# Expert weight parts are issued in another order and place: none at the mixer's end, three more places, and nine extra products behind the mixer's last output product

## The chip, the core and the metric

The kernel runs on one core of a Trainium2 chip. The engines of that core are TensorE (PE in the rows, PEld for its weight loads), VectorE (DVE), ScalarE (ACT), GpSimd (POOL) and SyncE (SP), which issues nearly all transfers. The metric is the device time of one execution in microseconds (us); lower is better.

## The reference, cut to what matters

Two blocks work on 256 tokens of width 1024, in float32. The first is a two-layer trunk. The second, where the change lies, is a mixer (attention and a recurrence, then an output product) followed by a mixture of 32 experts, of which each token uses two:

```python
x = x + jnp.concatenate([att, lru_out], axis=-1) @ w_out[l]      # the mixer's output product
h2 = rmsnorm(x, ffn_norm[l]).reshape(b * s, d)
y = hierarchical_moe(h2, ...)       # softmax over 4 groups, top 1; softmax over its 8 experts, top 2
x = x + y.reshape(b, s, d)
return rmsnorm(x, final_norm)

# inside hierarchical_moe, per group g:
hg = silu(einsum('nd,edf->nef', t, w_gate[g])) * einsum('nd,edf->nef', t, w_up[g])
y = y + einsum('nef,efd->nd', hg * combine[:, g, :, None], w_down[g])
```

All 32 experts' weights are read, 3 MiB each.

## The kernel before

The program is a row of blocks, one for each trunk layer, one for the mixer (`mixer`) and one for the experts (`experts`). Each engine has its own instruction list in each block, and all five meet at a barrier at a block's end (the branch at L1575 is the one behind the mixer); the next block's lists begin when the last engine has come to it.

**Expert weights.** An expert's weights come in three parts of 1 MiB (128 x 2048 float32): two with gate and up, one with down. `ExpertWeights` (the object `EW`) has a list `order` of all 96 parts in the order in which TensorE reads them, and 15 places in SBUF: six of its own (`expert_parts`), the four slots of the weight ring (`weight_ring`), and five that lie over the mixer's split operands (`expert_parts_behind`, over `x_h_hi` and others). Part n goes to place n mod 15. SP issues each part's transfer (L2058); from part 15 on, it first waits until TensorE has read the part that had the place. SP issues parts 0 to 5 within the mixer, 6 to 9 behind the last readers of the ring, and 10 to 14 when the mixer's last output product is ready. All that is still in the mixer's block. In the experts' block it issues the final norm's weights and then parts 15 to 95.

**Steps of the experts' block** (`main_rounds`, experts in pairs, 16 pairs): `turnx` (16 transposes of the rows, L2161, in four groups that use two PSUM banks in turn; VectorE scales each group into `hT`, L2355), `route` (32 passes, L2168), `rank`, which begins with `keep_busy`: six products whose result nothing reads (L267, 12 passes) while VectorE chooses the experts; then the first `gather`, and for each pair n `gu` (reads four parts, L2239), `turnh`, `down` (reads two parts, L2263) and `scatter` (L2283). Pairs 0 and 1 also have the `place` and `spread` steps between them, which copy all tokens' rows by expert into `XC` (`e_gathered`); from pair 2 on GpSimd cuts each pair's rows out of `XC`. So the reads of parts go: gu 0 parts 0 to 3, gu 1 parts 4 to 7, down 0 parts 8 and 9, and from there gu n four, down n-1 two.

The mixer's constants `par` (`mixer_params`) hold, among others, the selector `M_SEL` and the gate weights `M_WA` and `M_WX`, which only the mixer reads.

Of the kernel before, what the change touches and what calls it, by code (L numbers as in the profile page):

```python
# [36 lines left out]
NHALF = 4  # L37
# [22 lines left out]


M_ID, M_TRI, M_ONES, M_IOTA, M_CAUSAL, M_SEL = 0, 128, 256, 384, 896, 1024
M_EPS = M_SEL + 1024
M_ONE = M_EPS + 1
M_GI = M_EPS + 2
M_NORM1, M_NORM2 = M_GI + 8, M_GI + 16
# [2 lines left out]
M_BR = M_BF + 1  # L69
M_WF = M_BR + 36  # L70
M_WR = M_WF + 64
M_WA = M_WR + 288
M_WX = M_WA + 512
M_SLOT = M_WX + 512
M_W = M_SLOT + 1
M_TOK = 256
F_ID, F_ST, F_NORM1, F_W = 0, 128, 136, 144
# [2 lines left out]
PART = ESLOT // 3  # L80
OWN_PARTS = 6
# [1485 lines left out]
def mixer(nc, io, W, EW, jobs, sig, par, xlat, fixed):  # L1567
# [7 lines left out]
    with ExitStack() as ctx:  # L1575
# [42 lines left out]
        def _(pe):  # L1618
# [12 lines left out]
            for kind, i in steps:  # L1631
# [81 lines left out]
                elif kind == "ri":  # L1713
                    pe.wait_ge(*sig.conv.at(i + 1))
                    acc = PT.open(pe, J("ri", i))
                    for n, w in enumerate((M_WA, M_WX)):
                        last = pe.matmul(acc[:, n * T:(n + 1) * T], par[:, w + i * P:w + (i + 1) * P], Y[:, i, :],
                                         start=True, stop=True)
                    last.then_inc(*PT.done())
                elif kind == "cum":  # L1720
                    pe.wait_ge(*sig.cum.at(1))
                    for n in range(4):
                        acc = PT.open(pe, J("cb", n))
                        for h in (2 * n, 2 * n + 1):
                            last = pe.matmul(acc[:, (h % 2) * T:(h % 2 + 1) * T],
                                             par[0:8, M_SEL + h * P:M_SEL + (h + 1) * P], CUM[0:8, :],
                                             start=True, stop=True)
                        last.then_inc(*PT.done())
                elif kind == "score":
                    j, t = units[i]  # L1730
                    n = P * (t + 1)
                    if i == 0:
                        pe.wait_ge(*PJ.evacuated(J("q", 3)))
                        pe.wait_ge(*PJ.evacuated(J("k", 3)))
                        for x in range(2, 4):
                            pe.wait_ge(*PT.evacuated(J("cb", x)))
                    acc = [PS.open(pe, J("score", i, u)) for u in range(2)]
                    for u in range(2):
                        pe.matmul(acc[u][:, 0:n], Q[64 * u:64 * u + 64, j, t * P:(t + 1) * P], K[64 * u:64 * u + 64, j, 0:n],
                                  start=True, stop=False)  # L1740
                    for u in range(2):
                        h = 2 * j + u
                        decay = CB[:, 1:3, h, :] if t else CB[:, 0, h, :]
                        pe.matmul(acc[u][:, 0:n], ident, decay, start=False, stop=True).then_inc(*PS.done())
                elif kind == "turn":
                    for u in range(2):
                        pe.wait_ge(*PS.evacuated(J("score", i, u)))
                        acc = PT.open(pe, J("turn", i, u))
                        for b in range(units[i][1] + 1):
                            last = pe.transpose(acc[:, b * P:(b + 1) * P], PR[:, i % 2, u, b * P:(b + 1) * P], ident)  # L1750
                        last.then_inc(*PT.done())
                elif kind == "pv":
                    j, t = units[i]
                    if i == 0:
                        pe.wait_ge(*PJ.evacuated(J("v", 0)))
                        pe.wait_ge(*PJ.evacuated(J("v", 1)))
                    acc = PJ.open(pe, J("pv", i))
                    for u in range(2):
                        pe.wait_ge(*PT.evacuated(J("turn", i, u)))
                        c = (2 * j + u) * 64  # L1760
                        for b in range(t + 1):
                            last = pe.matmul(acc[64 * u:64 * u + 64, 0:P], V[:, b, c:c + 64],
                                             PTB[:, i % 2, u, b * P:(b + 1) * P], start=(b == 0), stop=(b == t))
                    pe.wait_ge(*sig.inverse.at(i + 1))
                    for u in range(2):
                        last = pe.matmul(acc[64 * u:64 * u + 64, P:2 * P], inverse[:, i % 4, u:u + 1].to_broadcast([P, 64]), ident,
                                         start=True, stop=True)
                    last.then_inc(*PJ.done())

        @block.scalar  # L1770
        def _(act):
# [190 lines left out]
        @block.sync  # L1962
        def _(sp):

            for a, b in ((0, P), (M_EPS, M_WF)):
                sp.dma_start(par[:, a:b], io["mixer_params"][:, a:b]).then_inc(*sig.small_in.dma())
            for a, b in ((P, M_EPS), (M_WF, M_W)):
                sp.dma_start(par[:, a:b], io["mixer_params"][:, a:b]).then_inc(*sig.par_in.dma())
            W.issue(sp, len(STREAM) - 4)
            EW.issue(sp, 3)  # L1970
            W.issue(sp, len(STREAM) - 2)
            EW.issue(sp, OWN_PARTS)
            W.issue(sp, len(STREAM))
            EW.issue_behind_stream(sp, W)
            sp.wait_ge(*PS.ready(J("out", 1, 1)))
            EW.issue(sp, OWN_PARTS + NHALF + LENT_PARTS)

# [45 lines left out]
class ExpertWeights:  # L2025
# [4 lines left out]
    def __init__(self, ctx, nc, dram, ring):  # L2030
# [9 lines left out]
        self.ring_slots = [HALF_OF[f"x.wo{h}", half] % NHALF for h, half in ((0, 1), (0, 0), (1, 1), (1, 0))]  # L2040
        self.place += [flat[:, n * PART:(n + 1) * PART] for n in self.ring_slots]
        self.place += [behind[:, n] for n in range(LENT_PARTS)]
        self.landed = [ctx.enter_context(nc.semaphore(f"expert_part{i}_landed")) for i in range(len(self.place))]
        self.used = Signal(ctx, nc, "experts_used")
        self.order = [(2 * n + u, part) for kind, n in MAIN_STEPS + OVER_STEPS if kind in ("gu", "down")
                      for u, part in (((0, 0), (0, 1), (1, 0), (1, 1)) if kind == "gu" else ((0, 2), (1, 2)))]
        self.index = {x: n for n, x in enumerate(self.order)}
        self.last_reader = {}
        self.issued = 0

    def issue(self, sp, upto):

        for n in range(self.issued, upto):
            place = n % len(self.place)
            if n >= len(self.place):
                sp.wait_ge(*self.last_reader[n - len(self.place)])
            i, part = self.order[n]
            sp.dma_start(self.place[place], self.dram[i % (G * E), :, part * PART:(part + 1) * PART])\  # L2058
                .then_inc(self.landed[place], 16)
        self.issued = upto  # L2060

    def issue_behind_stream(self, sp, W):

        for n, slot in enumerate(self.ring_slots):
            last = max(m for m in range(len(STREAM)) if m % NHALF == slot)
            sp.wait_ge(*W.last_reader[last])
            self.issue(sp, OWN_PARTS + n + 1)

    def take(self, pe, i, part):

        n = self.index[i, part]
        pe.wait_ge(self.landed[n % len(self.place)], 16 * (n // len(self.place) + 1))
        raw = self.place[n % len(self.place)]
        return raw.rearrange("p (k c) -> p k c", c=D if part == 2 else 2 * FF)

    def last_read(self, i, part, wait):
# [3 lines left out]
def experts(nc, io, out, EW, jobs, sig, par, xlat, store):  # L2080
# [7 lines left out]
    with ExitStack() as ctx:  # L2088
# [33 lines left out]
        WT = sb("place_weight", [P, 2, 2, G * E])  # L2122
        XC = sb("gathered", [P, KT, PLACES + CAP])
        XG = XC[:].rearrange("p k s -> p (k s)")[:, 0:2 * KT * 4 * CAP].rearrange("p (q k s) -> p q k s", q=2, k=KT)
        with nc.sbuf_tensor("e_select", [P, 2, 2, E * CAP], F32R) as SEL:
            pass
        XW = sb("windows", [P, WINDOWS, KT, 2 * CAP])
# [440 lines left out]

        @block.gpsimd
        def _(pool):  # L2570
            pool.memset(XC[:, :, PLACES:], 0.0)
            pool.wait_ge(*sig.first_place.at(1))
            for kind, n in main_work:
                if kind == "window":
                    pool.wait_ge(*PT.ready(J("gu", n - WINDOWS)))
                    if n == 2:
                        for k in (6, 7):
                            pool.wait_ge(*PT.evacuated(J("place", k)))
                    for u in range(2):
                        first = pool.value_load(OFFI[0:1, 2 * n + u:2 * n + u + 1], min_val=0, max_val=PLACES)  # L2580
                        last = pool.tensor_copy(window(n)[:, :, u * CAP:(u + 1) * CAP], XC[:, :, bass.ds(first, CAP)])
                    last.then_inc(*sig.window.one())
# [30 lines left out]

        @block.sync
        def _(sp):
            sp.dma_start(fin[:], io["final_norm"].partition_broadcast(P)).then_inc(*sig.fin_in.dma())
            EW.issue(sp, 6 * PAIRS)
            final_stores(sp, 0)
            sp.wait_ge(*sig.over_flag.at(1))
            with sp.register("sp_over") as r:  # L2620
                sp.reg_load(r, FLAGI[0:1, 0:1])
                with sp.If_ne(r, 0):
                    sp.wait_ge(*store.at(16 * len(stores)))
                    EW.issue(sp, 6 * ROUNDS * PAIRS)
                    final_stores(sp, 1)
                    sp.wait_ge(*store.at(32 * len(stores)))
            sp.wait_ge(*store.at(16 * len(stores)))
# [192 lines left out]
```

## Time and profile before

| | |
|---|---|
| runs | 1317.44, 1316.17, 1313.63 us, median 1316.17 |
| the profiled execution's own time | 1310.89 us, span 1309.1 us |
| mean granted clock of TensorE | 0.987 |
| busy in the span | PE 97%, DVE 52%, ACT 44%, POOL 6% |
| traffic | 239.19 MB by DMA |
| transfers of expert parts | 96 of 1024.0 KB: 42 to `expert_parts`, 24 to `weight_ring`, 30 to `expert_parts_behind` |

The profile is of one execution. Its span is cut in time from the first instruction, and rows give start and duration in it. A share of busy time is a mean over stages with different limits, so the rows further down are of two stretches: the passage from the mixer to the experts, and the experts' end.

### The profile page before, as it was taken

How to read it: one execution, taken by the hardware profiler on the slowest of the kernel's cores; microseconds unless marked ns; L12 is line 12 of the kernel's file. 1: busy time of each engine (PE TensorE's matmuls, PEld its weight loads, DVE VectorE, ACT ScalarE, POOL GpSimd, SP SyncE). 2: the span in 40 equal slices, each digit the busy share in tenths (PEclk: the TensorE clock that was granted, in tenths of full speed). 3: DMA queues.
4: the chain of work that ended last, by engine and by line, in shares of the span. 5: the costliest groups of instructions: out<-in, count | busy, mean ns of one | idle time of the engine just before them, and what ended most of it. 6: DMA issues, size and time to landing. Idle time of an engine off the chain costs nothing. (4 is left out here: it accounts for less than half of the span.)

```text
span 1309.1 us, 19317 instructions
## 1 busy us (share of the span) xinstructions
PE 1263.6 (97%) x7782; PEld 965.9 (74%) x7782; DVE 675.4 (52%) x1243; ACT 571.9 (44%) x924; POOL 84.4 (6%) x117
## 2 busy tenths in 40 slices
PE   6999999999999999998999999999998989999996
PEld 2767778776778888878977888998787765555553
DVE  2313765485544344456576776757735555323223
ACT  2447434554682232327675557644456521111112
POOL 0000011141000000000000231000000001010100
PEclk9999999999999999999999999999989989999998
DMA  9624022224522152223432231355355358999994
GB/s 384 234 98 159 33 97 98 97 97 165 223 97 97 65 193 97 97 97 141 161 129 97 98 130 66 137 218 193 120 223 228 119 214 325 422 421 420 420 421 181
DMA packets 34656, 239.19 MB, mean 183 GB/s; under 512 B 4480, under 2 KB 4736, under 8 KB 6656
## 3 DMA queue, kind: packets, MB, share of 16 engines
q1 hardware_dynamic: 34560, 237.88, 46.9%
q8 instruction: 65, 1.06, 0.3%
q14 instruction: 31, 0.25, 0.1%
HBM read 236.81 MB, written 1.05 MB: 182 GB/s over the span
## 5 line engine op out<-in xcount | busy, mean ns | idle before, releaser
L241 DVE TENSOR_TENSOR pieces_lo<-weight_ring,pieces_hi 128x1024 fp32r<-128x1024 f32 x156 | 192.3, 1237 | 239.4 <-ACT pieces_hi L233 238.9
L259 PE MATMUL proj<-h_hi,pieces_hi 128*128 128x512 f32 (+1 forms) x800 | 283.6, 355 | 2.8 <-PEq L562 1.7
L261 PE MATMUL proj<-h_hi,pieces_lo 128*128 128x512 f32 (+1 forms) x800 | 276.0, 345 | 0.0
L260 PE MATMUL proj<-h_lo,pieces_hi 128*128 128x512 f32 (+1 forms) x800 | 274.9, 344 | 0.0
L233 ACT ACTIVATE pieces_hi<-weight_ring 128x1024 fp32r<-128x1024 f32 x156 | 163.4, 1053 | 140.2 <-PE score L261 96.6
L259 PEld LDWEIGHTS proj<-h_hi,pieces_hi 128*128 128x128 f32 x800 | 151.0, 189 | 30.1 <-issue 10.7
L260 PEld LDWEIGHTS proj<-h_lo,pieces_hi 128*128 128x128 f32 x800 | 151.4, 189 | 21.4 <-issue 2.2
L261 PEld LDWEIGHTS proj<-h_hi,pieces_lo 128*128 128x128 f32 x800 | 150.9, 189 | 19.6
L259 PE MATMUL score<-l_y_hi,pieces_hi 128*128 128x512 f32 (+1 forms) x192 | 65.2, 340 | 0.9 <-DVE l_merged L1441 0.7
L259 PE MATMUL proj<-pieces_hi,h_hi 128*128 128x512 f32 x160 | 65.1, 407 | 0.0
L261 PE MATMUL score<-l_y_hi,pieces_lo 128*128 128x512 f32 (+1 forms) x192 | 65.0, 338 | 0.0
L260 PE MATMUL score<-l_y_lo,pieces_hi 128*128 128x512 f32 (+1 forms) x192 | 64.9, 338 | 0.0
L260 PE MATMUL proj<-pieces_lo,h_hi 128*128 128x512 f32 x160 | 63.4, 396 | 0.0
L261 PE MATMUL proj<-pieces_hi,h_lo 128*128 128x512 f32 x160 | 63.4, 396 | 0.0
L2527 DVE SCALAR_TENSOR_TENSOR e_out_lo<-score,e_slot_weight,e_out_hi 128x512 fp32r<-128x512 f32 x32 | 23.9, 750 | 72.7 <-ACT e_out_hi L2331 72.7
L1491 POOL TENSOR_TENSOR l_decayed<-l_b_fwd 128x256 f32<-128x256 f32 (+1 forms) x28 | 17.3, 617 | 645.8 <-PE turn L870 558.4
L2331 ACT ACTIVATE e_out_hi<-score,e_slot_weight 128x512 fp32r<-128x512 f32 x32 | 21.9, 687 | 73.7 <-PE score L2263 70.9
L2239 PE MATMUL turn<-expert_parts,e_windows 128*64 128x256 f32 x448 | 50.6, 381 | 1.8 <-DVE e_windows L2516 0.8
L2310 ACT ACTIVATE e_silu<-turn 128x256 f32<-128x256 f32 x16 | 6.1, 383 | 98.9 <-PE turn L2239 98.9
L2239 PEld LDWEIGHTS turn<-expert_parts,e_windows 128*64 128x64 f32 x448 | 32.5, 137 | 17.5 <-issue 1.8
L1870 DVE TENSOR_TENSOR x_pieces_lo<-weight_ring,x_pieces_hi 128x1024 fp32r<-128x1024 f32 x24 | 29.1, 1221 | 28.0 <-ACT x_pieces_hi L1784 28.0
L1157 ACT ACTIVATE l_decayed<-l_decayed 128x512 f32<-128x512 f32 (+1 forms) x56 | 26.1, 517 | 34.9 <-DVE l_decayed L1370 34.7
(513 smaller groups left out, 2279.4 us busy)
## 6 DMA issues: line engine op xcount, KB each, us to landing
weight_ring<-in_stream SPq DMA_DIRECT2D x110, 1024.0 KB, 4.9
expert_parts<-in_experts SPq DMA_DIRECT2D x42, 1024.0 KB, 16.5
expert_parts_behind<-in_experts SPq DMA_DIRECT2D x30, 1024.0 KB, 16.6
weight_ring<-in_experts SPq DMA_DIRECT2D x24, 1024.0 KB, 15.0
l_rows<-in_rows SPq DMA_DIRECT2D x2, 768.0 KB, 16.3
l_y_attn<-in_ada_first SPq DMA_DIRECT2D x1, 1024.0 KB, 5.1
l_y_gla<-in_ada_first SPq DMA_DIRECT2D x1, 1024.0 KB, 7.2
l_y_sgu<-in_ada_first SPq DMA_DIRECT2D x1, 1024.0 KB, 8.1
```

The lines of the kernel that those rows point to most:

```text
L233: act.activation(self.part(self.hi_ring[:, n % NPIECE, :], kind), self.raw(slot, c, kind), ACT.Copy)\
L241: eng.tensor_tensor(self.part(self.lo_ring[:, n % NPIECE, :], kind), self.raw(slot, c, kind), self.part(self.hi_ring[:, n % NPIECE, :], ki ...
L259: pe.matmul(out, sh, mh, start=start, stop=False)
L260: pe.matmul(out, sh, ml, start=False, stop=False)
L261: return pe.matmul(out, sl, mh, start=False, stop=stop)
L1157: act.activation(x[:, i % 2, T0:], x[:, i % 2, T0:], ACT.Exp, scale=1 / 16).then_inc(*done.one())
L1491: pool.tensor_tensor(k[:, :, 0, :], f[:, :, 0, h - 1:h].to_broadcast(n), f[:, :, 0, :], ALU.subtract)
L1870: dve.tensor_tensor(split_piece(lo_ring, *i), raw, split_piece(hi_ring, *i).bitcast(F32), ALU.subtract)\
L2239: last = pe.matmul(acc[64 * f:64 * f + 64, u * 256:(u + 1) * 256], rows[:, k, :], w[:, n, f * 256:(f + 1) * 256], start=(k == 0), stop=(k ...
L2310: act.activation(HS[:], gate, ACT.Silu).then_inc(*sig.silu_g.one())
L2331: act.activation(OUT_H[:, i % 2, h * 512:(h + 1) * 512], PS.tile(J("out", i, h))[:, :], ACT.Copy, scale=slot_weight(i)).then_inc(*sig.out_ ...
L2527: dve.scalar_tensor_tensor(OUT_L[:, i % 2, c], PS.tile(J("out", i, h))[:, :], slot_weight(i), OUT_H[:, i % 2, c].bitcast(F32), ALU.mult, A ...
```

## The change

No part is issued at the mixer's end any more. Three places are added: one over `M_SEL`, `M_WA` and `M_WX`, which are moved next to each other in `par`, and two over the front of `XC`. Parts 0 and 1 go to the two places in `XC`, each of which is used once, and are issued first in the experts' block. Parts 2 to 17 take the other 16 places, and from part 18 on part n takes the place of part n-16. GpSimd's clearing of the end of `XC` now waits for gu 0. On TensorE nine products of 256 columns on `x_h_hi`, whose results nothing reads, follow the mixer's last output product.

```diff
-M_EPS = M_SEL + 1024
+M_WA = M_SEL + 1024
+M_WX = M_WA + 512
+M_EPS = M_WX + 512
...
-M_WA = M_WR + 288
-M_WX = M_WA + 512
-M_SLOT = M_WX + 512
+M_SLOT = M_WR + 288
...
+            for u in range(2):
+                pe.wait_ge(*PT.evacuated(J("turn", 7, u)))
+            keep_busy(pe, PT.tile(J("turn", 7, 0)), HH[:, 0, :], T, 9)
...
-            EW.issue(sp, 3)
+            EW.issue(sp, range(2, 5))
             W.issue(sp, len(STREAM) - 2)
-            EW.issue(sp, OWN_PARTS)
+            EW.issue(sp, range(5, 2 + OWN_PARTS))
             W.issue(sp, len(STREAM))
             EW.issue_behind_stream(sp, W)
-            sp.wait_ge(*PS.ready(J("out", 1, 1)))
-            EW.issue(sp, OWN_PARTS + NHALF + LENT_PARTS)
...
+        self.at_start = len(self.place)
+        self.count_places = self.at_start + 3
...
+        for n in range(len(self.order)):
+            if n < 2:
+                place = self.at_start + 1 + n
+            elif n < 2 + self.at_start + 1:
+                place = n - 2
+            else:
+                place = self.place_of[n - self.at_start - 1]
+            self.loads.append(self.place_of.count(place) + 1)
+            self.place_of.append(place)
...
+            if self.loads[n] > 1:
+                sp.wait_ge(*self.last_reader[n - self.at_start - 1])
...
+        once = XC[:].rearrange("p k s -> p (k s)")
+        EW.lend(par[:, M_SEL:M_SEL + PART], once[:, 0:PART], once[:, PART:2 * PART])
...
         def _(pool):
+            pool.wait_ge(*PT.ready(J("gu", 0)))
             pool.memset(XC[:, :, PLACES:], 0.0)
...
         def _(sp):
+            EW.issue(sp, (0, 1))
             sp.dma_start(fin[:], io["final_norm"].partition_broadcast(P)).then_inc(*sig.fin_in.dma())
-            EW.issue(sp, 6 * PAIRS)
+            EW.issue(sp, range(2 + OWN_PARTS + NHALF, 6 * PAIRS))
```

On SP, around the barrier behind the mixer, the instructions stood so before (the output is written first, then the input; `L1575` is the end of the mixer's block):

```order
L2058 DMA weight_ring<-in_experts 128x2048 [waits x_piece_lo] x4
L2058 DMA expert_parts_behind<-in_experts 128x2048 [waits score_ready]
L2058 DMA expert_parts_behind<-in_experts 128x2048 x4
L1575 UNCONDITIONAL_BRANCH
L2614 UNCONDITIONAL_BRANCH [waits barrier_Pool_Activation_PE_DVE_SP_release]
L2616 DMA e_final_norm<-in_final_norm 128x1024
L2058 DMA expert_parts<-in_experts 128x2048 [waits experts_used] x3
L2058 DMA expert_parts<-in_experts 128x2048 [waits turn_ready]
```

And so they stand now:

```order
L2075 DMA weight_ring<-in_experts 128x2048 [waits x_piece_lo] x4
L1575 UNCONDITIONAL_BRANCH
L2633 UNCONDITIONAL_BRANCH [waits barrier_Pool_Activation_PE_DVE_SP_release]
L2075 DMA e_gathered<-in_experts 128x2048 x2
L2636 DMA e_final_norm<-in_final_norm 128x1024
L2075 DMA expert_parts_behind<-in_experts 128x2048 x5
L2075 DMA mixer_params<-in_experts 128x2048
L2075 DMA expert_parts<-in_experts 128x2048 [waits experts_used]
L2075 DMA expert_parts<-in_experts 128x2048 [waits turn_ready]
```

The five issues have moved from ahead of the barrier to behind it, with two parts ahead of them and one behind. Of the four issues that wait for reads of gu 0 (three for `experts_used`, one for `turn_ready`) two are left, for its third and its fourth part.

On TensorE, at the same place, the end of the mixer's list and the first transposes of `turnx` stand so now; the two rows of L267 are new:

```order
L261 MATMUL score<-x_pieces_hi,x_h_lo 128x512
L267 MATMUL turn<-x_h_hi 128x256 [waits turn0_evacuated,turn1_evacuated]
L267 MATMUL turn<-x_h_hi 128x256 x8
L1575 UNCONDITIONAL_BRANCH
L2556 UNCONDITIONAL_BRANCH [waits barrier_Pool_Activation_PE_DVE_SP_release]
L2179 MATMUL turn<-mixer_params,x_latent 128x128 [waits turn1_evacuated]
L2179 MATMUL turn<-mixer_params,x_latent 128x128 x3
```

The nine products stand ahead of the barrier, behind the last product whose result VectorE waits for.

## Rows read from the trace of the kernel before

**Rows 1.** Chain of work that ended last: start us, us, what.
```profile
1056.29 4.03 PE turn L2168 x32
1060.32 6.60 PE score L267 x12
...
1258.23 27.39 DMA expert_parts<-in_experts
```

**Rows 2.** Timeline of SP ahead of the barrier: start us, us, instruction, count.
```profile
1049.73 2.41 SPq L2058 DMA_DIRECT2D expert_parts_behind<-in_experts  x5
```

**Rows 3.** Timelines of PE and DVE there; in brackets idle before, releaser.
```profile
1052.59 3.70 PE L2161 MATMUL turn<-mixer_params,x_latent 128*128 128x128 f32 x16 [2.89 <-PEq L1575]
...
1049.74 0.69 DVE L1960 TENSOR_TENSOR x_latent<-x_latent,score 128x512 f32<-128x512 f32 x1 [0.67 <-PE score L261]
```

**Rows 4.** Stretches of 1 us: length, busy PE PEld DVE ACT POOL, clock, DMA share, GB/s.
```profile
1053.00:1054.00 1.00, 1.00 (x7) 1.00 (x5) 0.40 (x1) 0.97 (x3) 0.07 (x1) 0.50 1.07 451
1058.00:1059.00 1.00, 1.00 (x11) 1.00 (x10) 0.69 (x1) 1.00 (x2) 0.00 (x0) 1.00 0.99 418
1060.00:1061.00 1.00, 1.00 (x3) 0.60 (x3) 0.57 (x3) 0.61 (x1) 0.00 (x0) 0.50 1.06 451
1063.00:1064.00 1.00, 1.00 (x4) 0.47 (x3) 0.83 (x6) 0.00 (x0) 0.00 (x0) 1.00 0.97 389
```

**Rows 5.** Timelines of PEld and DVE from `turnx` to `rank`.
```profile
1061.12 0.34 PEld L267 LDWEIGHTS score<-x_latent 128*128 128x128 f32 x1 [0.52 <-issue]
1061.97 0.34 PEld L267 LDWEIGHTS score<-x_latent 128*128 128x128 f32 x1 [0.52 <-issue]
1064.18 0.19 PEld L267 LDWEIGHTS score<-x_latent 128*128 128x128 f32 x1 [0.24 <-issue]
1064.61 0.19 PEld L267 LDWEIGHTS score<-x_latent 128*128 128x128 f32 x1 [0.24 <-issue]
...
1053.60 0.69 DVE L2355 TENSOR_TENSOR e_hT<-turn,mixer_params 128x512 f32<-128x512 f32 x1 [3.18 <-PE turn L2161]
1060.36 0.26 DVE L2360 SCALAR_TENSOR_TENSOR e_logits<-turn,e_stats,mixer_params 128x36 f32<-128x36 f32 x1 [0.60 <-PE turn L2168]
1064.83 0.29 DVE L2379 TENSOR_TENSOR e_chosen<-e_t,e_group_one_hot 128x32 f32<-128x32 f32 x2
```

**Rows 6.** PE timeline: two neighbouring products of 256 columns, then gu 0.
```profile
1069.87 0.28 PE L2204 MATMUL turn<-e_select_first,e_rows_hi 128*128 128x256 f32 x1
1069.99 0.28 PE L2204 MATMUL turn<-e_select_first,e_rows_lo 128*128 128x256 f32 x1
...
1074.29 7.13 PE L2239 MATMUL turn<-expert_parts,e_windows 128*64 128x256 f32 x64 [0.83 <-DVE e_windows L2516]
```

**Rows 7.** SP timeline, issues of parts 23 and 24; L2058's times to landing.
```profile
1103.82 0.80 SPq L2058 DMA_DIRECT2D weight_ring<-in_experts  x2
DMA to landing us min/median/max: 4.7/16.2/30.5
```

**Rows 8.** Stretches of 5 us in the experts, columns as in rows 4.
```profile
1070.00:1075.00 5.00, 4.17 (x37) 3.83 (x37) 3.51 (x9) 0.00 (x0) 0.00 (x0) 1.00 0.00 0
1100.00:1105.00 5.00, 5.00 (x29) 1.90 (x30) 3.21 (x8) 1.93 (x4) 2.67 (x4) 1.00 0.27 79
1130.00:1135.00 5.00, 5.00 (x46) 3.28 (x47) 2.55 (x8) 0.93 (x2) 0.00 (x0) 1.00 1.01 421
```

**Rows 9.** PE timeline, the three waits for transfers at the end.
```profile
1270.94 3.65 PE L2263 MATMUL score<-expert_parts_behind,e_hidden_t 128*64 128x512 f32 x16 [0.79 <-DMA expert_parts_behind<-in_experts]
1280.68 1.95 PE L2239 MATMUL turn<-expert_parts,e_windows 128*64 128x256 f32 x16 [0.38 <-DMA expert_parts<-in_experts]
1285.87 3.65 PE L2263 MATMUL score<-expert_parts,e_hidden_t 128*64 128x512 f32 x16 [1.19 <-DMA expert_parts<-in_experts]
```

**Rows 10.** POOL timeline: the clearing of `e_gathered` and the first copies.
```profile
1052.55 0.52 POOL L2571 MEMSET e_gathered<- 128x512 f32 x1 [258.69 <-POOLq L1575]
1100.05 2.79 POOL L2581 COPY e_windows<-e_gathered 128x512 f32 x4 [46.98 <-ACT e_places_spread L2322]
```

More of the change, by code:

```diff
@@ L2042, in __init__ @@
         self.place += [behind[:, n] for n in range(LENT_PARTS)]
-        self.landed = [ctx.enter_context(nc.semaphore(f"expert_part{i}_landed")) for i in range(len(self.place))]
+        self.at_start = len(self.place)
+        self.count_places = self.at_start + 3
+        self.landed = [ctx.enter_context(nc.semaphore(f"expert_part{i}_landed")) for i in range(self.count_places)]
         self.used = Signal(ctx, nc, "experts_used")
@@ L2048, in __init__, with lend, issue @@
         self.last_reader = {}
[L2049 to L2056, printed above, removed]
+        self.place_of, self.loads = [], []
+        for n in range(len(self.order)):
[7 more added lines that the diff above has]
+            self.place_of.append(place)
+    def lend(self, *places):
+        self.place += places
+        assert len(self.place) == self.count_places
+    def issue(self, sp, parts):
+        for n in parts:
+            place = self.place_of[n]
+            if self.loads[n] > 1:
+                sp.wait_ge(*self.last_reader[n - self.at_start - 1])
             i, part = self.order[n]
@@ L2059, in issue @@
                 .then_inc(self.landed[place], 16)
-        self.issued = upto
     def issue_behind_stream(self, sp, W):
@@ L2066, in issue_behind_stream @@
             sp.wait_ge(*W.last_reader[last])
-            self.issue(sp, OWN_PARTS + n + 1)
+            self.issue(sp, [2 + OWN_PARTS + n])
     def take(self, pe, i, part):
         n = self.index[i, part]
-        pe.wait_ge(self.landed[n % len(self.place)], 16 * (n // len(self.place) + 1))
-        raw = self.place[n % len(self.place)]
+        pe.wait_ge(self.landed[self.place_of[n]], 16 * self.loads[n])
+        raw = self.place[self.place_of[n]]
         return raw.rearrange("p (k c) -> p k c", c=D if part == 2 else 2 * FF)
@@ L2623, in _ @@
                     sp.wait_ge(*store.at(16 * len(stores)))
-                    EW.issue(sp, 6 * ROUNDS * PAIRS)
+                    EW.issue(sp, range(6 * PAIRS, 6 * ROUNDS * PAIRS))
                     final_stores(sp, 1)
```

## The prediction

> **What bounds the kernel now.** I began with the chain of work that ended last, followed back from its end. Its last transfer was issued at about 1258.2 and took 27.39 us to land [rows 1], though a part lands in as little as 4.7 us [rows 7]: it stood in a queue some ten parts deep. Three times near the end TensorE waits for such a part, 0.79, 0.38 and 1.19 us [rows 9], 2.36 us together. Ahead of that transfer the chain is TensorE's own work all the way back to the passage from the mixer to the experts. So the tail has two runners, TensorE and the transfers, and they are nearly level: whoever speeds up the transfers alone wins at most 2.36 us, whoever speeds up TensorE alone runs into the transfers. Both get faster only if the start of both moves.
>
> Then I read the timelines at the passage. TensorE stands still for 2.89 us and starts again at 1052.59 [rows 3], so its last product was over at 1049.70. VectorE's last addition ends at 1049.74 + 0.69 = 1050.43 [rows 3]. SP issues its five parts until 1049.73 + 2.41 = 1052.14 [rows 2]. The next block begins 0.45 us after that, so SP is the last to reach the barrier.
>
> Then the clock, in stretches of 1 us: half speed (1.2 GHz, written 0.50) in the transposes behind the pause, full (2.4 GHz) in the routing products at 1058, half again at 1060, full at 1063 [rows 4]. The first fall comes behind a pause, the second behind routing products of only 36 columns, 4.03 us of them [rows 1], with no pause before it.
>
> Last, the transfers: none run from 1070 to 1075, few from 1100 to 1105, and without a break at 421 GB/s later [rows 8]. One part of 1 MiB takes 1.0486 MB / 421 GB/s = 2.49 us. The break ends when SP issues parts 23 and 24, at 1103.82 [rows 7]; they wait for the reads of down 0.
>
> **The change, part by part.** Call S the start of gu 0, 1074.29 before [rows 6].
>
> *A, the barrier.* SP no longer issues anything there. Two come into question as the last to arrive. VectorE is done at 1050.43. TensorE's nine products of 256 columns follow each other by 0.12 us (1069.99 - 1069.87 [rows 6]), so they end at about 1049.70 + 9 x 0.12 = 1050.78. With the 0.45 us, the next block starts at 1051.2 instead of 1052.59: 1.4 us earlier. Bounds: with VectorE last, 1050.88, a gain of 1.7; if each of the nine took its whole 0.28 us [rows 6], they would end at 1052.22 and nothing would be gained. I take 1.4, since products without a wait between them are spaced as in the row. They wait for two banks of the mixer's last attention unit, which were emptied long before, as the output product follows that.
>
> *B, the transposes.* With the nine products the pause shrinks from 2.89 us to about 0.4. I expect the first fall of the clock to go. The 16 transposes then don't take 3.70 us [rows 3]. Half would be 1.85, but there are two banks: the first group of four is ready after about 0.5 us (1053.60 - 1052.59 = 1.01 at half speed [rows 3, 5]), VectorE takes 0.69 for each group [rows 5], and the third and fourth group each wait for a bank. By that, PE is through after 0.5 + 2 x 0.69 + 0.5 = 2.4 us, a gain of 1.3. Bounds 0 (the clock falls all the same) and 1.3. I take 1.0, since a fall may only move a little.
>
> The Trainium skill, "TensorE: Matmul & The Clock Gate", Part 4 (PE-mode transpose), speaks against B: transposes do not count as TensorE's work as products do, and the full clock does not come on in them. By that rule the nine products would be followed by a stretch that lets the clock fall anyway. This trace speaks otherwise: nothing but transposes ran on TensorE from 1052.59 to 1056.29, and the clock came back to full behind them.
>
> *C, the six products of rank.* They are 12 passes and take 6.60 us [rows 1]. At half speed the passes start 0.85 us apart, at full speed 0.43 [rows 5]; all at full would be 5.2 us, a gain of 1.4. VectorE does not need longer: from the last logits at 1060.36 to the end of the choice at 1064.83 + 0.29 = 1065.12 it takes 4.76 us [rows 5], so TensorE is what is waited for. But the second fall has no pause ahead of it, and the routing products are the same, so some fall will probably come again, here or within them. Bounds: -0.4 (it covers more of the six) and 1.4. I take 0.7.
>
> S moves by A + B + C = 1.4 + 1.0 + 0.7 = 3.1 us, to 1071.2; bounds 1.0 and 4.4. Behind rank the clock was full already and nothing there changes, so the steps up to down 0 and gu 2 move by the same.
>
> *D, the transfers.* Three places more sounds like three parts ahead, 7.5 us. It is one. The transfers stand still before gu 0 whether 15 or 18 parts are in SBUF, so what counts is how many can be issued when places come free. Once gu 0 has read its four parts, that was 15 + 4 = 19; now it is 18 + 2 = 20, because the two places in `XC` are not used again. The part issued behind down 0's first read was part 23 and is now part 24. So the stream that runs without a break starts 3.1 us earlier and has one part less to bring, 2.49 us: it ends 5.6 us earlier. Against TensorE it gains 2.49, a little more than the 2.36 us of waits; all three waits go, and TensorE is 3.1 + 2.36 = 5.5 us earlier at the end. Bounds of D: 0 and 2.36.
>
> *Covered.* Parts 0 and 1 are now issued at about 1051.2 and land at 1056 and 1058.4 (4.7 us for the first, then one part's time); gu 0 needs them at 1071.2, so 13 us cover them. The other six with the final norm's weights follow by about 1075; of these the first two are read by gu 2, the others later still, and gu 2 starts behind down 0, past 1100. POOL's clearing (0.52 us) moves behind gu 0, which ends at 1074.29 + 7.13 = 1081.4 before; POOL's first copy comes at 1100.05 [rows 6, 10], so 18 us cover it, and without them it would cost its 0.52. The constants come in the same number of bytes.
>
> *Sum.* 1310.89 - 5.5 = 1305.4 us against the profiled execution. That one lies 5.3 us below the median of the runs, 1316.17, so for the median I predict 1316.17 - 5.5 = 1310.7 us (-0.42%).
>
> **The rivals.**
> 1. *The clock stays as it was* (B and C nothing). For: the second fall had no pause ahead of it, and 0.4 us of pause remain. Against: rows 4 show the full clock up to the long pause. Then 1.4 + 2.36 = 3.8 us: 1312.4. By the rule of the Trainium skill on transposes it would come to this too.
> 2. *The transfers give nothing back* (D nothing). The margin of one part over the waits is 2.49 - 2.36 = 0.13 us, and one late packet per part would eat it. For: that narrowness. Against: the stream runs at an even 421 GB/s. Then only S counts: 3.1 us, 1313.1. With the clock unmoved as well, 1.4 us, 1314.8.
> 3. *Slower: gu 0 waits for parts 0 and 1.* They are the first things TensorE needs and are now issued last of the early ones. If the eight early parts shared the transfer engines rather than coming one after another, they would all land near 1075: S would be 1075 instead of 1071.2, and the sum 5.5 - 3.8 = 1.7. It turns slower only when they land past 1071.2 + 5.5 = 1076.7, and by over 0.3% past 1080.6, giving 1320. Against: the least time to landing is 4.7 us, and the queue's depth shows as time, part behind part.
> 4. *Nothing happens at the barrier:* if the nine products are not through before 1052.1, A is 0. The sum is 4.1, 1312.1.
>
> **How the numbers follow.** About 0.3% (3.9 us) is what a measurement of this kernel can tell from no change. Forecast 0.55; rival 1 0.2 and rival 4 0.05, both on the edge, half of them below 0.3%; rival 2 0.15, within; rival 3 0.05. Faster: 0.55 + 0.12 = 0.67; same 0.29; slower 0.04. Range: the quick end is S at its bound, 4.4 + 2.36 = 6.8 us, with 1.5 us for the spread of the runs (1313.63 to 1317.44): 1308.0. The slow end takes in rivals 1, 2 and 4 and leaves out most of the case with clock and transfers both unmoved: 1314.2.
>
> **What would show it.** SP: no part between the ring's and the barrier, two to `e_gathered` right behind it. The first transpose at about 1051.2 (A). The clock at 1.00 in the transposes, which take about 2.4 us (B). The six products in 5.2 to 6.6 us (C). gu 0 at about 1071.2, with no wait for a transfer. The part behind down 0's first read at about 1100.7, and no waits for transfers at the end, or less than 0.5 us together (D). I am wrong if gu 0 waits for a part, if the transposes again take 3.7 us, or if the three waits at the end are still there.

## The result and the profile after

The changed kernel takes 1304.18 us (median of 4 runs, 1303.26 to 1306.34), the kernel before on the same chip 1315.85 (4 runs, 1313.63 to 1317.44). The ratio is 0.9915, with a 95% interval of 0.9896 to 0.9934. It is faster, by about twice the forecast, and 1304.18 lies below the range of 1308.0 to 1314.2.

The profiled executions differ less: 1310.89 before, 1303.26 after. Of these 7.6 us, 0.97 lie ahead of the change: the mixer's last output product starts at 1048.34 instead of 1049.31, and TensorE's instructions up to it are the same. From that product to gu 0 it was 24.97 us and is 20.97; I call this stretch *the passage*. From gu 0 to the end of the span it was 234.81 and is 232.15. That is 0.97 + 4.00 + 2.66 = 7.6.

The chain of work that ended last, which answers to [rows 1] (start us, us, what):

```profile
1052.95 3.76 PE turn L2186 x32
1056.71 5.23 PE score L267 x12
...
1250.73 27.61 DMA expert_parts_behind<-in_experts
1278.59 3.67 PE score L2281 x16
```

The routing products take 3.76 us instead of 4.03, the six products of `rank` 5.23 instead of 6.60. The chain's last transfer still stands in a deep queue, but lands at 1278.34 instead of 1285.62.

TensorE's timeline, which answers to [rows 3, 6, 9]; in brackets the idle time before and what ended it:

```profile
1048.57 1.23 PE L267 MATMUL turn<-x_h_hi 128*128 128x256 f32 x9
1050.10 1.06 PE L2179 MATMUL turn<-mixer_params,x_latent 128*128 128x128 f32 x8 [0.30 <-PEq L1575]
1051.51 1.26 PE L2179 MATMUL turn<-mixer_params,x_latent 128*128 128x128 f32 x8 [0.35 <-DVE e_hT L2373]
1052.95 3.76 PE L2186 MATMUL turn<-mixer_params,e_hT 128*128 128x36 f32 x32 [0.18 <-DVE e_hT L2373]
1056.54 5.40 PE L267 MATMUL score<-x_latent 128*128 128x512 f32 x12
...
1069.32 3.67 PE L2257 MATMUL turn<-e_gathered,e_windows 128*64 128x256 f32 x32 [0.83 <-DVE e_windows L2534]
...
1278.59 3.65 PE L2281 MATMUL score<-expert_parts_behind,e_hidden_t 128*64 128x512 f32 x16 [0.30 <-DMA expert_parts_behind<-in_experts]
```

The pause of 2.89 us is now 0.30, and the nine products stand ahead of it. The transposes, one piece of 3.70 us before, are two pieces with a wait for VectorE between them, 2.67 us in all (1050.10 to 1052.77). gu 0 starts at 1069.32, behind VectorE and not behind a transfer. Of the three waits at the end one of 0.30 is left.

Stretches of 1 us, columns as in [rows 4]:

```profile
1050.00:1051.00 1.00, 0.90 (x8) 0.86 (x8) 0.24 (x1) 0.93 (x1) 0.00 (x0) 1.00 0.03 8
1052.00:1053.00 1.00, 0.82 (x7) 0.47 (x5) 0.85 (x3) 0.71 (x3) 0.00 (x0) 1.00 0.91 369
1055.00:1056.00 1.00, 1.00 (x12) 1.00 (x11) 1.00 (x2) 0.98 (x2) 0.00 (x0) 1.00 1.02 434
1058.00:1059.00 1.00, 1.00 (x4) 0.49 (x3) 0.86 (x7) 0.00 (x0) 0.00 (x0) 1.00 1.00 344
```

The granted clock, third from the right, is 1.00 (2.4 GHz) in the transposes, the routing products and the six products.

SP's timeline, which answers to [rows 2, 7], then GpSimd's [rows 10]:

```profile
1050.04 0.80 SPq L2075 DMA_DIRECT2D e_gathered<-in_experts  x2
1050.90 0.43 SPq L2636 DMA_DIRECT2D e_final_norm<-in_final_norm  x1
1051.37 2.73 SPq L2075 DMA_DIRECT2D expert_parts_behind<-in_experts  x5
1054.14 0.45 SPq L2075 DMA_DIRECT2D mixer_params<-in_experts  x1
...
1098.86 4.30 SPq L2075 DMA_DIRECT2D weight_ring<-in_experts  x4
```

```profile
1076.51 0.53 POOL L2590 MEMSET e_gathered<- 128x512 f32 x1 [281.95 <-PE turn L2257]
1095.09 2.79 POOL L2600 COPY e_windows<-e_gathered 128x512 f32 x4 [18.06 <-ACT e_places_spread L2340]
```

The eight early parts are issued behind the barrier. The issue behind down 0's first read comes 29.54 us behind gu 0's start (1098.86 - 1069.32), before it was 29.53 [rows 6, 7].

### The profile page after: what moved, and what is told of

Read it like the earlier page. It is cut to its first block and busy times, and to the rows that moved or that the text cites. A ratio compares the mean times of both kernels' runs of the same rounds, so it can differ in the third digit from the quotient of the medians.

```text
span 1301.5 us, 19336 instructions
## 1 busy us (share of the span) xinstructions
PE 1258.6 (97%) x7791; PEld 962.8 (74%) x7791; DVE 675.7 (52%) x1243; ACT 571.9 (44%) x924; POOL 84.5 (6%) x117
## 3 DMA queue, kind: packets, MB, share of 16 engines
HBM read 236.81 MB, written 1.05 MB: 183 GB/s over the span
## 5 line engine op out<-in xcount | busy, mean ns | idle before, releaser
L2257 PE MATMUL turn<-expert_parts,e_windows 128*64 128x256 f32 x416 | 46.8, 380 | 0.6 <-DVE e_gathered L2523 0.6
```

The source lines that it names most:

```text
L2257: last = pe.matmul(acc[64 * f:64 * f + 64, u * 256:(u + 1) * 256], rows[:, k, :], w[:, n, f * 256:(f + 1) * 256], start=(k == 0), stop=(k ...
```

## The experiments

My theory after the result: mechanism as forecast, but its size depends on where the clock falls and returns, which differs from execution to execution. The rivals: the one profile of before was typical and the transfers give more than 2.36 us, or the comparison overstates the gain. The kernels ran in three groups, each beside the kernel before: 1313.42 us (23 runs, 1309.53 to 1317.48) in the first, 1312.78 (29 runs, 1307.71 to 1318.45) in the second, 1313.64 (15 runs, 1309.23 to 1318.19) in the third. This table of all profiles is worked out from the timelines (start to start, in us; A to C are the prediction's parts, the last column is the three waits at the end):

```
             last    A: to   B:     routing  C: six    rank to  passage  gu 0    waits
             output  turnx   turnx           products  gu 0              to end
before       1049.31  3.28   3.66   3.88     6.63      7.53     24.97    234.81  2.36
same         1047.63  3.32   3.77   6.85     8.02      7.53     29.49    234.34  2.25
look1        1051.00  3.54   3.77   4.41     7.77      7.54     27.03    234.19  2.14
look2        1050.84  3.44   3.77   6.85     7.89      7.54     29.48    234.14  2.26
look3        1049.37  3.28   3.77   6.85     7.99      7.54     29.43    234.49  2.36
busy_only    1048.08  3.44   2.85   3.59     6.93      7.54     24.35    234.21  2.14
moved        1046.60  1.43   2.85   4.59     7.58      7.54     24.00    234.28  2.31
no_nine      1049.43  1.43   2.85   4.62     7.55      7.54     23.99    231.82  0
four         1049.62  1.43   2.85   4.56     7.61      7.54     24.00    232.00  0.24
moved_nine   1049.30  1.76   2.85   3.59     5.23      7.53     20.96    234.43  2.34
fifteen      1049.15  1.76   2.85   3.59     5.23      7.53     20.97    234.38  2.28
after        1048.34  1.76   2.85   3.59     5.23      7.54     20.97    232.15  0.30
again        1051.33  1.76   2.85   3.59     5.23      7.53     20.96    231.77  0
again2       1050.35  1.76   2.85   3.59     5.23      7.53     20.96    231.70  0
```

**The two kernels unchanged** (first group; no edit: `same` is the kernel before, `again` the changed one).

> The kernel before, unchanged, for a second profile of it. The theory of the prediction (the change saves about 7.6 us of work that the first profile of before shows, and that profile was of an execution some 5 us quicker than most) expects a time equal to before within 0.3%, about 1316, and a profile longer than 1310.9, with the extra 5 us in one place: either more clock falls or longer waits for transfers at the end. Rival (runs of before and after were taken under different conditions): nothing longer in the profile, and the change worth only 0.5 to 0.6% when both are run side by side.

> The changed kernel, unchanged, side by side with before. If the 11.7 us between the medians are the change's own, the ratio is 0.991; if about 5 us of them came from the conditions of the runs, it is 0.994 to 0.996.

`same` took 1312.13 us (12 runs), ratio 0.9994 (0.9981 to 1.0008): nothing but the spread. `again` took 1305.19 (6 runs), ratio 0.9935 (0.9920 to 0.9950), so 0.65% or 8.5 us. That lies between the two values expected, nearer to the one for a comparison that overstates the gain: of the 11.7 us between the first medians, about 3 did not come again. The kernel before took 1313.42 us here, not the 1316 that was expected of it. The profile of `same` has the half clock through the whole of the transposes and of routing, its passage takes 29.49 us.

**The early issues alone** (first group): the kernel before, with parts 10 to 14 issued behind the barrier, by the experts' block; nothing else changed.

```diff
-            sp.wait_ge(*PS.ready(J("out", 1, 1)))
-            EW.issue(sp, OWN_PARTS + NHALF + LENT_PARTS)
```

> Before with one edit: parts 10 to 14 are issued behind the barrier, in the experts' block, not at the mixer's end. Theory: the barrier is passed about 1.5 us earlier (A), the pause of TensorE shrinks from 2.9 to about 1.3 us, the transfers start up to 1 us later which nothing feels; 1.4 to 2 us faster unless the shorter pause alone keeps the clock, then up to 4. Rival (the barrier is held by something else): no change within 0.1%.

1309.39 us (12 runs), ratio 0.9972 (0.9958 to 0.9986): 3.7 us. The pause is 1.04 us, and the clock lasts through the transposes, but not through routing:

```profile
1048.03 1.06 PE L2159 MATMUL turn<-mixer_params,x_latent 128*128 128x128 f32 x8 [1.04 <-PEq L1575]
1050.88 4.79 PE L2166 MATMUL turn<-mixer_params,e_hT 128*128 128x36 f32 x32 [0.18 <-DVE e_hT L2353]
1055.47 7.75 PE L267 MATMUL score<-x_latent 128*128 128x512 f32 x12
```

And by stretches of 1 us it is full in routing's front, half from 1054, full again at 1061, with TensorE busy share 1.00 in each:

```profile
1052.00:1053.00 1.00, 1.00 (x11) 1.00 (x11) 0.29 (x1) 1.00 (x2) 0.00 (x0) 1.00 0.99 410
1054.00:1055.00 1.00, 1.00 (x6) 1.00 (x7) 0.16 (x1) 1.00 (x1) 0.00 (x0) 0.50 1.03 434
1061.00:1062.00 1.00, 1.00 (x4) 0.48 (x3) 0.66 (x1) 0.00 (x0) 0.00 (x0) 1.00 1.01 426
```

**The early issues and the nine products, without new places** (first group).

```diff
+            for u in range(2):
+                pe.wait_ge(*PT.evacuated(J("turn", 7, u)))
+            keep_busy(pe, PT.tile(J("turn", 7, 0)), HH[:, 0, :], T, 9)
...
-            sp.wait_ge(*PS.ready(J("out", 1, 1)))
-            EW.issue(sp, OWN_PARTS + NHALF + LENT_PARTS)
```

> The same with the nine products behind the mixer's last output product as well; still 15 places. Theory: A, B and C together, 4.0 us at the start of gu 0 against the first profile of before, and the three waits for transfers at the end stay (2.4 us): 0.3% faster than before. Rival (the stream of transfers decides the end, and the places bring more than the 2.4 us): the start of gu 0 moves by 4 us too, but the changed kernel stays more than 4 us faster than this one.

1306.15 us (6 runs), ratio 0.9946 (0.9930 to 0.9962): 7.1 us, where 0.3% was expected. The passage is that of the changed kernel to 0.01 us, and the three waits at the end stand as they did before:

```profile
1266.92 3.65 PE L2264 MATMUL score<-expert_parts_behind,e_hidden_t 128*64 128x512 f32 x16 [0.78 <-DMA expert_parts_behind<-in_experts]
```

**The changed kernel without the nine products** (second group).

```diff
-            for u in range(2):
-                pe.wait_ge(*PT.evacuated(J("turn", 7, u)))
-            keep_busy(pe, PT.tile(J("turn", 7, 0)), HH[:, 0, :], T, 9)
```

> The changed kernel without its nine products; everything else as changed. Clock theory (most of the change's gain over the forecast is the clock in the passage, which before is low for longer in most executions than in the first profile): the passage from the mixer's last product to gu 0 is 24 us or more and different from execution to execution, and the time is 2 us or more above the changed kernel with a wide spread. Rival (the stream of transfers brings the extra): the time stays within 1.5 us of the changed kernel.

1306.97 us (12 runs), ratio 0.9958 (0.9941 to 0.9975); the changed kernel unchanged took 1303.66 in this group (`again2`, 7 runs, ratio 0.9940, 0.9917 to 0.9963), so 0.60% or 7.9 us. The passage is that of `moved`, 23.99 us: by the profiles the nine products are worth 3.0 us of it.

```profile
1050.87 1.06 PE L2176 MATMUL turn<-mixer_params,x_latent 128*128 128x128 f32 x8 [1.05 <-PEq L1575]
1053.72 4.81 PE L2183 MATMUL turn<-mixer_params,e_hT 128*128 128x36 f32 x32 [0.19 <-DVE e_hT L2370]
```

The spread of its times is 9.3 us (1300.59 to 1309.91). That of `again2` is 6.8, where 3 or less was expected: six runs lie within 3.0 us and one at 1308.93. With one profile of `no_nine`, it isn't shown that its passage differs from execution to execution.

> The changed kernel once more, as the standard for the other three on the same chip: 0.9935 of before, with a spread of 3 us or less, and a passage of 21.0 us with the clock full all through.

**One place fewer** (second group): 15 places in circulation and the two that are used once, without the one in `par`.

```diff
-        self.count_places = self.at_start + 3
+        self.count_places = self.at_start + 2
...
-                place = self.place_of[n - self.at_start - 1]
+                place = self.place_of[n - self.at_start]
...
-        EW.lend(par[:, M_SEL:M_SEL + PART], once[:, 0:PART], once[:, PART:2 * PART])
+        EW.lend(once[:, 0:PART], once[:, PART:2 * PART])
```

> The changed kernel without the place in the mixer's constants, so 15 places go round as before and the two in front of the gathered rows are used once: 2 + 15 + 2 = 19 parts can be issued by the end of gu 0, as before. Prediction's step D: the passage stays 21 us, the three waits for transfers (0.8, 0.4, 1.2 us) are back, and the time is 2.4 us above the changed kernel. Rival (what counts is how many parts are in SBUF ahead of gu 0, 17 against 15): the waits stay away or shrink, within 1 us of the changed kernel.

1307.02 us (12 runs), ratio 0.9954 (0.9938 to 0.9969). The passage keeps 20.97 us, the end has its three waits back:

```profile
1266.76 0.61 PE L2281 MATMUL score<-weight_ring,e_hidden_t 128*64 128x512 f32 x1 [0.73 <-DMA expert_parts_behind<-in_experts]
...
1276.50 1.95 PE L2257 MATMUL turn<-expert_parts_behind,e_windows 128*64 128x256 f32 x16 [0.39 <-DMA expert_parts_behind<-in_experts]
...
1281.67 3.65 PE L2281 MATMUL score<-expert_parts,e_hidden_t 128*64 128x512 f32 x16 [1.17 <-DMA expert_parts<-in_experts]
```

**Unread products alone** (second group): the kernel before, its early issues where they were, with three products in f32 (six passes) behind the last output product.

```diff
+            for u in range(2):
+                pe.wait_ge(*PT.evacuated(J("turn", 7, u)))
+            keep_busy(pe, PT.tile(J("turn", 7, 0)), Q[:, 0, :], T, 3)
```

> Before with products behind the mixer's last output product alone: three float32 products of 256 columns on the mixer's queries, 6 passes, about 1.3 us, results unread (the split operands can't be read there, as parts land on them). The five issues stay ahead of the barrier and hold it. Clock theory: the pause of TensorE is 1.5 us instead of 2.9, the clock holds in most executions, the passage is 22 to 23 us, and the time is 4 to 6 us below before. Rival (the barrier's 1.5 us and the shorter pause matter, not the products): within 2 us of before.

1310.89 us (12 runs), ratio 0.9981 (0.9965 to 0.9996): 2.5 us (by the interval 0.5 to 4.6), where my theory had asked for 4 to 6 and its rival for less than 2; the passage is 24.35 us, not 22 to 23. The issues still hold the barrier (the pause is 1.75 us behind the products), and the clock lasts through transposes and routing but falls in the six products:

```profile
1051.52 1.06 PE L2164 MATMUL turn<-mixer_params,x_latent 128*128 128x128 f32 x8 [1.75 <-PEq L1575]
1054.37 3.76 PE L2171 MATMUL turn<-mixer_params,e_hT 128*128 128x36 f32 x32 [0.19 <-DVE e_hT L2358]
1057.96 7.09 PE L267 MATMUL score<-x_latent 128*128 128x512 f32 x12
```

**Three more profiles of the kernel before** (third group, no edit, one execution each: 1314.01, 1316.25 and 1315.08 us).

> The kernel before, one more profile. Clock theory: the passage from the mixer's last product to gu 0 lies between 24 and 30 us, by how long the clock stays at half behind the pause, and the rest of the experts' block is 234.5 us whatever the passage. Rival (the spread of before lies elsewhere, in the transfers or ahead of the mixer's end): the passage is again 25.0 or 29.5 us with no bearing on the total.

> As the look before it: a passage of 24 to 30 us, and 234.5 us behind it.

> As the look before it: a passage of 24 to 30 us, and 234.5 us behind it.

`look2` and `look3` repeat `same`. In `look1` the clock comes back within the transposes (they end at 1058.06), as in the first profile, but falls again at 1061 and is still down at 1066, so its passage of 27.03 us lies between (stretches of 1 us):

```profile
1057.00:1058.00 1.00, 1.00 (x7) 0.68 (x5) 0.64 (x2) 0.17 (x1) 0.00 (x0) 0.71 1.06 451
1060.00:1061.00 1.00, 1.00 (x11) 1.00 (x11) 0.86 (x1) 1.00 (x2) 0.00 (x0) 1.00 0.97 410
1061.00:1062.00 1.00, 1.00 (x7) 1.00 (x6) 0.59 (x2) 0.98 (x2) 0.00 (x0) 0.50 1.04 442
1066.00:1067.00 1.00, 1.00 (x2) 0.34 (x1) 0.83 (x5) 0.00 (x0) 0.00 (x0) 0.50 0.69 270
```

TensorE in `look2`:

```profile
1054.27 3.84 PE L2161 MATMUL turn<-mixer_params,x_latent 128*128 128x128 f32 x16 [3.05 <-PEq L1575]
1058.04 7.04 PE L2168 MATMUL turn<-mixer_params,e_hT 128*128 128x36 f32 x32
1064.89 8.05 PE L267 MATMUL score<-x_latent 128*128 128x512 f32 x12
```

Its routing products take 7.04 us where the first profile had 4.03 [rows 1], on the same 32 instructions. The clock says why:

```profile
1054.00:1055.00 1.00, 0.73 (x4) 0.76 (x5) 0.00 (x0) 0.75 (x1) 0.53 (x1) 0.50 1.02 418
1061.00:1062.00 1.00, 1.00 (x7) 1.00 (x6) 0.67 (x2) 0.98 (x2) 0.00 (x0) 0.50 1.00 426
1069.00:1070.00 1.00, 1.00 (x2) 0.34 (x1) 0.90 (x6) 0.00 (x0) 0.00 (x0) 0.50 0.00 0
1071.00:1072.00 1.00, 1.00 (x4) 0.46 (x3) 0.08 (x1) 0.00 (x0) 0.00 (x0) 1.00 0.00 0
```

It is 0.50 from the pause until most of the six products are through, with no return in between as at 1058 in [rows 4].

**Four unread products** (third group).

```diff
-            keep_busy(pe, PT.tile(J("turn", 7, 0)), HH[:, 0, :], T, 9)
+            keep_busy(pe, PT.tile(J("turn", 7, 0)), HH[:, 0, :], T, 4)
```

> The changed kernel with four products in place of nine. They end about 0.5 us sooner, so VectorE's addition is the last at the barrier and it is passed 0.3 us earlier, but TensorE's pause is 0.4 us longer. If the clock needs little to hold, the passage is 20.7 us and the time that of the changed kernel; if the nine are needed, the clock falls in the routing products in some executions, the passage is 22 to 24 us there, and the spread is like that of the kernel without products (9 us).

1307.73 us (10 runs), ratio 0.9940 (0.9918 to 0.9962). The profiled passage is 24.00 us, as without any; the four leave a pause of 0.58:

```profile
1049.85 0.63 PE L267 MATMUL turn<-x_h_hi 128*128 128x256 f32 x4
1051.06 1.06 PE L2179 MATMUL turn<-mixer_params,x_latent 128*128 128x128 f32 x8 [0.58 <-PEq L1575]
1053.91 4.76 PE L2186 MATMUL turn<-mixer_params,e_hT 128*128 128x36 f32 x32 [0.19 <-DVE e_hT L2373]
```

Its times fall in two groups, seven from 1306.9 to 1309.22 and three from 1300.24 to 1300.56. The profile belongs to the first; of the three there is none.

## Why the prediction was wrong

**What failed** is the sum's last sentence, "so for the median I predict 1316.17 - 5.5 = 1310.7". It took a saving priced on one execution and subtracted it from the median of three others, though it said itself that this execution lay 5.3 us below that median. The result lies 6.5 us below 1310.7, and both terms have a part in it.

The base was too high. In the three later groups the kernel before has medians of 1313.42, 1312.78 and 1313.64 us, about 2.9 below 1316.17. Why the first three runs were slower is not shown.

The saving was too small. Side by side the kernels differ by 8.5 us in the first group and 7.9 in the second, not by 5.5. What the change shortens differs from execution to execution: the five profiles of before have passages of 24.97, 27.03, 29.43, 29.48 and 29.49 us, mean 28.1, and the one that I priced is the shortest. All five with both edits have 20.96 or 20.97. So the passage gains 4.0 us against the first profile, and 7.1 against the mean. With 2.5 from the transfers that makes 9.6 us, which is 1.1 and 1.7 more than was measured side by side; the difference is less than the spread of either kernel's runs and isn't accounted for.

Against its own profile the sum was short as well, 3.1 us at gu 0 where 4.0 came, by the terms for routing and for C below. That 1310.89 - 5.5 = 1305.4 lies near the changed kernel's medians of 1303.66 to 1305.19 is in part luck: a saving that was too small was taken from an execution quicker than most.

**A, the barrier:** 1.4 us forecast, 1.5 to 1.8 measured (3.28 to 3.54, now 1.76). Right. The nine products end at 1049.80, behind VectorE's last addition, as expected, and release follows in 0.30 instead of 0.45.

**B, the transposes:** 1.0 forecast, 0.8 to 0.9 measured. Right in size, though the transposes take 2.67 us where the working with two banks had 2.4.

**Routing:** costed at nothing, since the products are the same. They gain 0.3 us against the first profile, but 0.8 to 3.3 against the others. This is the largest term that was missing. In the first profile the clock had come back just in time for routing [rows 4]; in three of the other four it had not.

**C, the six products:** 0.7 forecast with a bound of 1.4; measured 1.4 against the first profile, 2.5 to 2.8 against the others. I expected some fall to remain, because the second fall had no pause ahead of it in [rows 4]. With the nine products behind a barrier that SP doesn't hold, no fall remains anywhere in the passage, in five profiles of five.

**D, the transfers:** 2.36 us forecast; from gu 0 to the end 16 places take 231.89 us (mean of five), 15 places 234.36 (mean of nine, without and with the other edits): 2.47. Right, and `fifteen` shows that the place in `par` does it. In the profile after, 0.30 of the waits was left, in that of `four` 0.24, in the three others none.

**Covered:** right. Parts 0 and 1 land 4.8 and 6.9 us after their issue, and gu 0 starts 19.28 us behind the first of them. GpSimd's clearing lies 18 us ahead of its first copy.

**The rivals.** A clock that stays (rival 1) and nothing at the barrier (rival 4) are out by the table, transfers that give nothing (rival 2) by `fifteen`, a wait for parts 0 and 1 (rival 3) by the start of gu 0. Rival 1 takes the full clock up to the long pause from rows 4, which begin behind the pause; in the same profile the granted clock was 1.00 in each stretch of 1 us from 1046 to 1052.

**The transposes and the clock.** The prediction set the first profile against a rule of the Trainium skill. In that profile the clock came back behind 3.7 us of nothing but transposes; in `look1` it did too, within 3.52 us of them; in `same`, `look2` and `look3` it stayed at 0.50 behind 3.84 us of the same, into routing and through it. The Trainium skill, "TensorE: Matmul & The Clock Gate", Part 4 (PE-mode transpose), has it that transposes don't bring the full clock on. Three of these traces agree, `before` and `look1` speak against it; one execution was too few to dismiss it. What the rule would have meant for this change, a clock that falls again behind the nine products, did not come in any of five profiles. In `moved`, `no_nine` and `four` the clock did fall behind a short pause and the transposes, within routing; whether the transposes had a part in that, no run here separates.

In the profiles neither edit alone holds the clock: with the early issues alone (3.7 us) it falls within routing, with unread products alone (2.5 us, other products than the nine) it falls in the six products, and with both edits (7.1 us) not at all. That the two give more than their sum of 6.2 us is not shown, as the interval of the 7.1 is 5.0 to 9.2. Behind a pause of 1.04 us (`moved`), 1.05 (`no_nine`) or 0.58 (`four`, behind four products) the clock fell within routing, behind nine products and 0.30 us it did not. The pause's length alone doesn't decide: `busy_only`, with 1.75 us behind six passes, kept the clock longer than `moved` did with 1.04. How much the products ahead of the pause do and how much its length, these runs, one profile each, don't separate.

**Open:** the three runs of `four` near 1300.4 us, and one of `no_nine` at 1300.59, are below every run of the changed kernel but are in no profile. The two groups of `four` lie some 7.6 us apart, more than the 3.3 us between its profiled passage of 24.00 us and the 20.7 expected of it with the full clock, so the passage alone may not explain them. Part of any spread lies ahead of the change: the mixer's last product starts between 1046.60 and 1051.33 in 14 profiles. No version tried is shown to beat the changed kernel.

## What to carry to other kernels

Before pricing a stretch in which the clock falls, take several profiles of the unchanged kernel: one may show the passage at its shortest, and a saving priced on it must not be subtracted from the median. A median of three runs can itself be off: here the later ones lay 2.9 us lower. Where transposes and products of few columns stand behind a barrier, as here, look at what holds the barrier and at what TensorE does up to it together: the edits were worth 3.7 and 2.5 us apart and 7.1 in one, and only in one did they leave no fall of the clock in the profile. Count places by what the stream can have in flight when it restarts: three more were one part ahead, and 2.47 us.

## What was not expected of the hardware

- In `look2` the clock stayed at 0.50 behind the pause through 3.84 us of transposes, 7.04 of routing and most of 8.05 of the six products, though TensorE had no break in it. The Trainium skill, "TensorE: Matmul & The Clock Gate", Part 1, says that the number of products run at half clock differs from run to run of one kernel. The traces agree: the same routing products took 3.88, 4.41 and three times 6.85 us.
- The nine products, 1.23 us of work that nothing reads, save 3.0 us of the passage (`no_nine` 23.99, `again2` 20.96).
